# Two MLP layers of a decoder trunk: other orders of evictions, next weight units, X additions and X parts

## The diff under test

It has four parts.

1. In a step, VectorE does the evictions c21 and f1 before the low parts of the next units, and puts one X addition ahead of each of the first three. ScalarE squares the second relu row before it rounds unit 1 of the next step, and no longer after it.
2. At the head of `mlp`, c21 and f1 stand before the low parts of units 11 and 12, and ScalarE's second square before their high parts.
3. At the entries the X parts are made in another order. p1 is made with b11 and t1 in the first layer; b21 and p2 come ahead of product 7 (in layer 0 one pair at each of j = 4, 5, 6), and t2, b22, t3 behind product 7, in the order in which TensorE uses them. The slots and counts follow.
4. GpSimd makes the four differences `c3` of an entry (j < 4) in place of VectorE, in line with its first weight sums. VectorE keeps all square sums.

```diff
@@ constants @@
-X_COUNT = {"b11": lambda i: 2 * i + 1, "t1": lambda i: 2 * i + 2, "p1": lambda i: 9 + i,
-           "b21": lambda i: 13 + 5 * i, "p2": lambda i: 14 + 5 * i, "t2": lambda i: 15 + 5 * i,
-           "b22": lambda i: 16 + 5 * i, "t3": lambda i: 17 + 5 * i, "n4": lambda i: 33 + i}
-X_SLOT = {"p1": lambda i: i, "b21": lambda i: 4 + 5 * i, "p2": lambda i: 5 + 5 * i, "t2": lambda i: 6 + 5 * i,
-          "b22": lambda i: 7 + 5 * i, "t3": lambda i: 8 + 5 * i}
+PARTS_LATE = [(name, 3) for name in ("b21", "p2")] + [("t2", 2), ("t2", 3)] \
+    + [(name, i) for name in ("b22", "t3", "n4") for i in range(4)]
+PARTS = ([(name, i) for i in range(4) for name in ("b11", "p1", "t1")]
+         + [(name, i) for i in range(3) for name in ("b21", "p2")] + [("t2", 0), ("t2", 1)] + PARTS_LATE,
+         [(name, i) for i in range(4) for name in ("b11", "t1")] + [("p1", i) for i in range(4)]
+         + [(name, i) for i in range(3) for name in ("b21", "p2")] + [("t2", 0), ("t2", 1)] + PARTS_LATE)
+X_COUNT = tuple({part: n + 1 for n, part in enumerate(parts)} for parts in PARTS)
+X_SLOT = {part: n for n, part in enumerate(p for p in PARTS[1] if p[0] not in ("b11", "t1", "n4"))}
@@ GpSimd, weight_sums @@
+                def first(r):
+                    at = (1, 3, 5) if layer == 0 else (4, 5, 6)
+                    for j in range(KT - 1):
+                        if j < 4:
+                            k = X_ORDER[layer][j]
+                            read_wait(pool, f"oute{j}" if layer == 0 else f"outo{j}")
+                            pool.tensor_tensor(x_temp("c3", j), X[:, k, XW:2 * XW], X[:, k, 0:XW], ALU.subtract)\
+                                .then_inc(xs_temp, 1)
+                        if j == at[0]:
+                            s1(16)
+                        if j == at[1]:
+                            s2(0)
+                        if j == at[2]:
+                            s4(0)
+                            s3(4 * HG * layer + 3)
 
                 if layer == 0:
...
-                sums(0, None, 16, 4 * HG * layer + 3)
+                first(2 * layer + 1)
                 sums(8, 8, 32, 4 * HG * layer + 7)
@@ ScalarE, residual_mlp @@
-                        front(j)
+                        b11(j)
+                        if layer == 0:
+                            p1(j)
+                        t1(j)
...
-                    if j == KT - 2:
+                    if layer == 1 and j == KT - 2:
                         for i in range(4):
-                            rest(i)
+                            p1(i)
                         for i in range(3):
-                            pair(i)
+                            outer(i)
+                        sum_of("t2", 0)
+                        sum_of("t2", 1)
+                    if layer == 0 and j >= 4:
+                        for i in {4: (0,), 5: (1,), 6: (2,), 7: ()}[j]:
+                            outer(i)
+                        if j == KT - 2:
+                            sum_of("t2", 0)
+                            sum_of("t2", 1)
                 act.wait_ge(ssq_add, SSQ_N * (r - 1) + 6)
                 snapshot(layer, 0, 1)
-                pair(3)
+                outer(3)
+                sum_of("t2", 2)
+                sum_of("t2", 3)
+                for i in range(4):
+                    b22(i)
+                snapshot(layer, 1, 3)
+                for i in range(4):
+                    sum_of("t3", i)
                 up_hi(layer, 6, 6, 2, 16, 0)
-                snapshot(layer, 1, 3)
                 up_hi(layer, 7, 7, 3, 16, 0)
                 for i, (b, (_, lo, up)) in enumerate(zip(B_NORM, NSUM)):
                     act.wait_ge(sum_done, 3 * (r - 1) + i + 1)
@@ -1773,8 +1824,8 @@
                             down_hi(layer, j, 20 + j, m + AFTER[after], i * 32 + 64)
@@ ScalarE, mlp @@
+                    squared(1, i * 2 + 4)
                     following(1, "u7")
-                    squared(1, i * 2 + 4)
                     following(2, "d0")
...
                 squared(0, 1)
+                squared(1, 2)
                 up_hi(layer, 3, 11, AFTER["u5"], None, 4)
                 up_hi(layer, 4, 12, AFTER["u6"], None, 4)
-                squared(1, 2)
                 with act.Fori(0, HG - 2) as i:
                     step(i)
@@ VectorE, x_rests and residual_mlp @@
-                def front(i):
-                    tt(x_temp("c3", i), x(i, 1), x(i, 0), ALU.subtract).then_inc(xs_temp, 1)
-                    lo("b11", i, x(i, 0), g(i))
-                    lo("t1", i, x_temp("c3", i), g(i))
-
...
-                        front(j)
+                        b11(j)
+                        if layer == 0:
+                            p1(j)
+                        t1(j)
                     else:
...
-                    if j == KT - 2:
+                    if layer == 1 and j == KT - 2:
                         for i in range(4):
-                            rest(i)
+                            p1(i)
                         for i in range(3):
-                            pair(i)
-                pair(3)
+                            outer(i)
+                    if layer == 0 and 4 <= j < KT - 1:
+                        outer(j - 4)
+                sum_of("t2", 0)
+                sum_of("t2", 1)
+                outer(3)
+                sum_of("t2", 2)
+                sum_of("t2", 3)
+                for i in range(4):
+                    b22(i)
+                for i in range(4):
+                    sum_of("t3", i)
 
             def residual(r):
@@ VectorE, mlp @@
                     p5(n)
                     c22(m)
                     unit_lo(layer, 19, u + 12, down_source(3))
+                    c21(m, e)
+                    f1(m, e)
 
                     def following(j):
                         if not last:
...
+                    add(0)
                     following(0)
-                    c21(m, e)
+                    add(1)
                     following(1)
-                    f1(m, e)
-                    add(0)
-                    add(1)
+                    add(2)
                     following(2)
-                    add(2)
                     add(3)
                     following(3)
                     add(4)
...
                 up_lo(layer, 1, 9, 10)
                 c12(0, 0, 0)
                 up_lo(layer, 2, 10, 11)
                 p5(0)
                 c22(0)
+                c21(0, 0)
+                f1(0, 0)
                 up_lo(layer, 3, 11, 12)
                 up_lo(layer, 4, 12, 13)
-                c21(0, 0)
-                f1(0, 0)
                 with dve.Fori(0, HG - 2) as i:
                     step.loop(i, 1)
                     turn(i)
```

More of the change, by code:

```diff
@@ L402, in split_wait, with sq_base @@
             eng.wait_ge(w_ready, per + (n + 1))
+        def sq_base(r):
+            return KT + 4 + KT * (r - 1)
         def early(n):
@@ L644, in weight_sums, with s1, s2, s4 @@
             def weight_sums(layer):
-                def sums(units, earlier, raws, count):
+                def s1(raws):
                     pool.wait_ge(raw_in[layer][F1], raws)
-                    if earlier is not None:
-                        pool.wait_ge(u_ready[layer], earlier)
                     pool.tensor_tensor(W_SUM, W_A21, W_A22, ALU.add).then_inc(u_sum, 1)
+                def s2(units):
                     pool.wait_ge(u_ready[layer], units + 2)
                     pool.tensor_tensor(W_SUM, W_SUM, W_A11, ALU.subtract).then_inc(u_sum, 1)
+                def s4(units):
                     pool.wait_ge(u_ready[layer], units + 4)
                     pool.tensor_tensor(W_SUM, W_A12, W_SUM, ALU.subtract).then_inc(u_sum, 1)
+                def s3(count):
                     pool.wait_ge(u_sum, count)
                     pool.tensor_tensor(W_A11, W_A11, W_A21, ALU.subtract).then_inc(u_sum, 1)
+                def sums(units, earlier, raws, count):
+                    pool.wait_ge(u_ready[layer], earlier)
+                    s1(raws)
+                    s2(units)
+                    s4(units)
+                    s3(count)
+                def first(r):
[13 more added lines that the diff above has]
+                            s3(4 * HG * layer + 3)
                 if layer == 0:
@@ L1085, in segment @@
                         if wait:
-                            pe.wait_ge(xs_ready, X_PARTS * layer + X_COUNT[name](i))
+                            pe.wait_ge(xs_ready, X_PARTS * layer + X_COUNT[layer][name, i])
                         hi, lo = (xs(layer, name, i, part) for part in range(2))
@@ L1369, in residual_mlp @@
                 order = X_ORDER[layer]
-                front, rest, pair = x_split(r)
+                b11, p1, t1, outer, sum_of, b22 = x_split(r)
                 if layer == 0:
@@ L2513, in temps, with b11, p1, t1 @@
                     stt(c4, x(i + 4, 0), g(i + 4), c2, ALU.mult, ALU.subtract).then_inc(xs_temp, 1)
-                def rest(i):
```

(18 more changed lines are left out.)

30 lines of the change are left out of this document (15 added, 15 removed).

## The program it belongs to

```python
def channel_mixer(x, g_norm, w_up, w_down):
    h = jnp.square(jax.nn.relu(rmsnorm(x, g_norm) @ w_up))
    return h @ w_down
...
        yp = yp + channel_mixer(yp, norm_mlp[layer], w_up[layer], w_down[layer])
        ys = ys + channel_mixer(ys, norm_mlp[layer], w_up[layer], w_down[layer])
```

## Baseline

| | us |
|---|---|
| median of 3 runs | 2370.6 |
| lowest and highest run | 2364.07, 2377.54 |
| the profiled execution, by its own time | 2380.95 |
| its span, first to last instruction | 2379.2 |

### One profiled run, no edit

One profiled execution on the slowest core, in us unless ns is written; L12 is line 12 of the kernel. 1 busy time (PEld: TensorE's weight loads), 2 busy tenths in 40 slices (PEclk: granted clock), 3 DMA queues, 4 the chain that ended last, 5 costly groups with the idle time before them and its releaser, 6 DMA issues.

```text
span 2379.2 us, 34746 instructions
## 1 busy us (share of the span) xinstructions
PE 2249.2 (95%) x13598; PEld 2174.5 (91%) x13598; DVE 1437.1 (60%) x1946; ACT 808.0 (34%) x1115; POOL 187.8 (8%) x167
## 2 busy tenths in 40 slices
PE   8999999988999999999999999998999999999997
PEld 8998888978999999999988998998999999999996
DVE  8776674765555555555557765675555555555555
ACT  5223631552222222222225555352222222222224
POOL 0000000001100111011000000011011101110101
PEclk9999998999999999999999999999999999999999
DMA  4334323411111111111121111101111111111112
GB/s 166 107 102 121 100 80 115 148 35 50 35 37 51 53 35 35 53 53 35 35 69 45 43 47 40 50 19 37 51 53 35 35 53 53 35 35 53 53 35 74
DMA packets 59124, 140.58 MB, mean 59 GB/s; under 512 B 6416, under 2 KB 30640, under 8 KB 59056
## 3 DMA queue, kind: packets, MB, share of 16 engines
q1 hardware_dynamic: 52720, 121.84, 16.2%
q0 software_dynamic: 3888, 14.16, 1.9%
q10 hardware_dynamic: 2448, 3.64, 0.4%
HBM read 120.62 MB, written 18.99 MB: 59 GB/s over the span
## 4 chain that ended last, share of the span: by engine, by line
PE 68%; DVE 12%; DMA 7%; issue 6%; ACT 4%; POOL 2%; SPq 1%; DVEq 0%; ACTq 0%; POOLq 0%
PE acc L681 48%; PE ms L1089 9%; DMA WR<-in_w_mlp 6%; PE acc L1089 5%; DVE TT L1903 3%; DVE WL L1903 3%; PE ms L681 2%; ACT WH L1297 2%; POOL cst L650 2%; DVE TT L1906 1%; DVE XL L1906 1%; PE acc L930 1%; SPq L599 1%; DVE X L1903 1%; DVE HB L1906 1%
## 5 line engine op out<-in xcount | busy, mean ns | idle before, releaser
L681 PE MATMUL acc<-HH,WH 128*128 128x352 f32 x1536 | 516.8, 336 | 80.2 <-DVE TT L1906 72.8
L1903 DVE TENSOR_TENSOR X<-X,acc 128x1056 f32<-128x1056 f32 (+1 forms) x288 | 342.8, 1191 | 341.4 <-PE acc L681 341.4
L681 PE MATMUL acc<-HL,WH 128*128 128x352 f32 x1536 | 510.7, 332 | 0.0
L681 PE MATMUL acc<-HH,WL 128*128 128x352 f32 x1536 | 509.1, 331 | 0.0
L1903 DVE TENSOR_TENSOR WL<-WR,WH 128x512 fp32r<-128x512 f32 (+1 forms) x339 | 256.2, 764 | 299.3 <-ACT WH L1297 274.9
L681 PEld LDWEIGHTS acc<-HH,WH 128*128 128x128 f32 x1536 | 300.6, 196 | 90.9 <-DVE TT L1906 81.5
L681 PE MATMUL acc<-XH,WH 128*128 128x352 f32 x1072 | 358.3, 334 | 11.9 <-ACT XP L1498 2.5
L681 PE MATMUL acc<-XL,WH 128*128 128x352 f32 x1072 | 348.0, 325 | 0.0
L681 PE MATMUL acc<-XH,WL 128*128 128x352 f32 x1048 | 340.9, 325 | 0.0
L681 PEld LDWEIGHTS acc<-HL,WH 128*128 128x128 f32 x1536 | 300.7, 196 | 1.3
L681 PEld LDWEIGHTS acc<-HH,WL 128*128 128x128 f32 x1536 | 300.3, 195 | 0.0
(11 more groups left out here) (407 smaller groups left out, 3480.8 us busy)
## 6 DMA issues: line engine op xcount, KB each, us to landing
WR<-in_w_mlp SPq DMA_DIRECT2D x128, 512.0 KB, 3.6
WR<-in_w_stream POOLq DMA_DIRECT2D x27, 512.0 KB, 4.6
WR<-in_w_stream SPq DMA_DIRECT2D x24, 512.0 KB, 3.6
X<-in_x_t SPq DMA_DIRECT2D x8, 528.0 KB, 9.4
LA<-in_x_t SPq DMA_DIRECT2D x24, 176.0 KB, 2.5
xz_scratch<-LA SPq DMA_DIRECT2D x24, 176.0 KB, 1.8
X<-xz_scratch SPq DMA_DIRECT2D x8, 528.0 KB, 6.3
out_y_t<-X SPq DMA_DIRECT2D x12, 352.0 KB, 2.4
```

The lines of the kernel that those rows point to most:

```text
L681: return pe.matmul(out, lhs, rhs, start=start, stop=stop)
L1903: return dve.tensor_tensor(out, a, b, op)
```

## Timing with the edit

The kernel now needs 4.5% less time.

| | before | after |
|---|---|---|
| median, us | 2372.69 (4 runs) | 2263.12 (4 runs) |
| lowest and highest run | 2364.07, 2377.54 | 2261.55, 2269.82 |
| profiled execution | 2380.95 | 2263.22 |
| its span | 2379.2 | 2261.4 |
| mean granted clock | 0.970 | 0.989 |

The ratio is 0.9547, with a 95% interval of 0.9513 to 0.9582: 4.5% faster. The prediction was 2270, in a range of 2252 to 2299. In the file after the change the helpers have moved: L681 is L715, L1089 is L1123, L1903 is L1954, L1906 is L1957, and ScalarE's L1297, L1364, L1750 are L1326, L1398, L1801; L1796 is the square.

The account below looks back on a forecast made before the run. TensorE, 95% busy, was the bound, held by 30 stalls on VectorE's late f1 and the clock drops behind them. Steps' gain 105 less entries' loss 2 gave 103 us; between 2278 and 2268 by base, 2270 was taken, range 2252 to 2299.

Parts of the forecast that it names:

- U: In a step, the end of the up segments, when TensorE starts down product 0; zero point for predicted times.
- Rival (b): In the steps, product 1 waits for something besides f1: no gain, 2370 us, chance 0.04.
- (c): In the steps, X additions stand behind low parts hanging on a late load: slower, 2415 us, chance 0.03.
- (a): In the steps, the clock still falls or an X addition becomes a short wait: 2298 us, chance 0.12.
- The size of part 1: In the MLP steps, removing the stall at product 1 and the half-clock stretches gains 105 us together.
- The margin of 0.1 us a step: In each step, a possible further saving of 0.1 us without TensorE's restart, left out of the sum.
- The waits were paid twice: In the steps, most stalls also lowered TensorE's clock: 48.39 us a step instead of 46.86.
- The entries: At both layers' entries together, a gain of 1.6 less 3.0 for half-clock stretches: a loss of 1.4, say 2 us.
- The chain on the second up: At the MLP head, squares, GpSimd's sum, roundings and a snapshot hold t1 until 8.2 us after the first up.
- the half-clock stretch behind t1: At each entry, slow matmuls following the idle time at the second up, counted once, 1.5 us each.
- The charge: At the entries, GpSimd's eight differences disturb VectorE by 0.2 us each, at most 6 us in all.
- The base: Whole kernel: profiled execution 10 us above the median, so 2278 or 2268 us depending on why; 2270 taken.

Follow-up runs that it names:

- e1: Kernel before the change with only the step reorder (c21, f1 and ScalarE's square early, X additions between low parts): 2258.48 us, ratio 0.9525.
- e2: Changed kernel with the steps back in their old order, keeping the head, entry and GpSimd changes: 2370.29 us, ratio 0.999.
- e5: Changed kernel with c21 and f1 in each step behind unit 0's low part but ahead of unit 1's: 2273.90 us, ratio 0.9587.
- e6: Changed kernel with the first X additions again behind the low parts of units 0 and 1, c21 and f1 early: 2275.17 us, ratio 0.9584.
- c_after: The changed kernel timed again, unaltered, on the same chip as three follow-up kernels: 2263.46 us, ratio 0.955.
- e4: Changed kernel with head order unit 11, c21, f1, unit 12 on VectorE and ScalarE's old order there: 2251.92 us, ratio 0.948.
- e9: Changed kernel with the four c3 differences of each entry made by VectorE again, not GpSimd: 2266.92 us, ratio 0.9567.
- e10: Kernel before with the step reorder and VectorE head order unit 11, c21, f1, unit 12, without entry and GpSimd changes: 2257.68 us, ratio 0.9523.
- e3: Changed kernel with the old head order: c21 and f1 behind units 11 and 12, second square behind their high parts: 2259.66 us, ratio 0.9516.
- e7: e4 with ScalarE's snapshot 2 moved ahead of its four n4 X parts: 2253.60 us, ratio 0.9495.

## Afterwards

### Why the prediction was right, step by step

**Product 1 waits for f1, and f1 for its place in the queue.** Shown: e1 has all the gain, e2 none, and e5, with one low part ahead of f1, gives back a part (10.4 us). Each time worked out from U stands in the trace of after: f1's relu ends at U + 0.71 (said 0.8), add(0) runs U + 3.1 to 4.3 (3.1 to 4.3), following(0) ends at 4.9 (5.0), add(1) at 7.2 (7.2), following(1) runs 7.2 to 7.9 (7.2 to 7.9), squared(1) ends at 2.4 (2.5), and GpSimd's second sum starts at 7.9 (8). Rival (b), that product 1 waits for something else, is out, and so is (c): no addition was late. e6 shows that the place that (a) and (c) name is the next to give way: with both low parts ahead of the additions these do become a wait.

**The size of part 1.** Predicted 105 us, measured 111.9 in e1. The margin of 0.1 us a step that the prediction left out is there and is larger: a step of e1 takes 44.21 us, not 44.42, and 28 x 0.21 = 5.9 of the 6.9 us. The last 1.0 was not followed up.

**The waits were paid twice.** The clock over the loops went from 0.97 and 0.98 to 1.00, as said; rival (a) is out.

**The entries.** The chain on the second up was predicted as 8.2 us from the first up's end: it took 504.90 - 496.9 = 8.0, with TensorE idle for over 4 us, behind GpSimd's sum. t1 was to come 1.8 us earlier in layer 0 and 0.2 later in layer 1; it came 2.7 and 1.0 us earlier, each beside the stretches of before. The first entry's gap is 4.8 us (said about 5), the second's is gone. Mis-sized is the half-clock stretch behind t1: 1.5 us each, taken from the 48.39 - 46.86 of a step. The ones in this execution cost 2.7 and 2.2. In c_after, where the gap is the same 4.36 us, the one of layer 0 cost 1.4, so the size varies from one execution to the next. Missed altogether is that a step of after takes 44.29 us where one of e1 takes 44.21, 30 x 0.087 = 2.6 us (last section). The loops agree with both: those of e4, which have no half-clock stretch, are 1.3 us longer than e1's, 15 x 0.087, and those of after 4.0 and 3.5. The errors cancel, by luck: beside e1 the entries of after give 3.6 + 1.4 and its loops lose 4.0 + 3.5, together -2.5 us. The prediction said -2, and the medians of e1 and of after, not taken side by side, say about -5.

**GpSimd beside VectorE.** The charge was 0.2 us for each difference, at most 6 us in all. VectorE's rows near the first entry in the changed kernel, and GpSimd's:

```profile
448.51 1.61 DVE L1957 SCALAR_TENSOR_TENSOR XL<-X,par,XH 128x352 fp32r<-128x352 f32 x1
450.05 0.57 DVE L1957 SCALAR_TENSOR_TENSOR XZ<-HB,par,HL 128x352 fp32r<-128x352 f32 x1
...
447.26 0.95 POOL L682 TENSOR_TENSOR HB<-X 128x352 f32<-128x352 f32 x1 [4.13 <-DVE X L1954]
448.17 1.58 POOL L659 TENSOR_TENSOR cst<-cst,WR 128x512 f32<-128x512 f32 x1
```

A low part of 0.57 us took 1.61 beside GpSimd's sum of 1.58. By the Trainium skill, page "SBUF — State Buffer", section "Who interferes with whom", a VectorE instruction with two SBUF inputs contends with a GpSimd instruction that reads SBUF. The trace agrees, nearly to a full block: a low part of 0.57 us that began only when the sum was done, at 449.75, would end at 450.32, and this one ended at 450.12. And yet e9 shows that for this kernel it is worth nothing: VectorE's queue is not what the entry's end hangs on.

**The base.** The profiled execution of before lay 10 us above its median. The prediction left open whether these were half-clock stretches. They were: the part of the program ahead of the first entry's gap had a clock of 0.95 and took 9.6 us more than in after, with 0.98, and the executions of e1 and e4 show that such a difference comes without a change to that part. Against the medians the change gave 109.6 us: the steps' 111.9 less some 2 to 5 for the entries and the slower step. Of the 7 us by which 2270 lies high, the margin of a step explains 28 x (44.42 - 44.29) = 3.6; the rest is within the spread of the medians. The forecast's own range was given as 2254 to 2288; its bounds (a gain of 10 or a loss of 8 beside 105, and either base) make 2256 to 2284, and the measured time lies in both.

**Still open.** A load that lands late was not tried, so the price of rival (c) stands as argued.

### What to carry to other kernels

On an engine with an in-order queue, put the instruction that frees the bottleneck's buffer ahead of every one that hangs on a transfer or on a third engine, and work out for the displaced ones when each is wanted; here part 1 is the whole gain. The nearest run to the move of c21 and f1 alone is e6, which keeps 97 of the 109 us that c_after gains; that move by itself was not run. Where a chain of several engines leads to a wait, start the longest branch first: f1 ahead of unit 11 cost 3 us of idle time and some of the clock in each layer; f1 behind unit 11 and ahead of unit 12 was the best of the three orders. A gain at an entry that ends in front of another engine's chain is worth nothing until that chain is shortened; that it is then worth something, e4 beside e10 suggests and does not prove.

### What the runs showed that was not expected

- How long the clock stays down does not follow from the length of the gap alone. The gap of 4.36 us at t1 was followed by 20 slow matmuls in layer 0 of after and 17 in layer 1, but by 10 and 19 in c_after. The one of 4.84 us ahead of p1 came with a clock of 0.50 for 3.4 us in after and 6.8 us in e3. In e3 the gap of 2.8 us at b11 came with no slow matmul, and the one of 3.5 us with 3.4 us at 0.50 (these, too, from start to start). Of the 14 full steps of layer 0 in before, with stalls of about 2.4 us, 9 took over 48.1 us and 5 took 46.7 to 47.0. The waits in e5 and e6, all but one at most 0.3 us, left the loop's clock at 1.00.
- The front part differs by 10 us between the executions of before and after, with a mean clock of 0.95 or 0.98, and by 14 us between before and e1, where it is the same program. So differences of a few us between single executions say nothing of a change.
- TensorE's pace in the down products, from start to start with the clock at 1.00, is either 160.0 or 161.1 ns. The kernels without a wait in their loops keep one pace throughout: 160.0 in e1 and e10, 161.1 in after, c_after, e3, e4 and e7 to e9, on three chips. A whole step of 276 matmuls, without a stall in it, in e10 and then in e3:

```profile
613.74:657.95 44.21, 44.21 (x278) 44.21 (x277) 25.20 (x32) 12.44 (x19) 5.17 (x4) 1.00 0.15 48
```

```profile
610.10:654.40 44.30, 44.30 (x279) 44.30 (x277) 25.19 (x32) 12.43 (x19) 5.17 (x4) 1.00 0.14 48
```

In the kernels with a wait in the steps both paces stand in one execution. By the last 72 matmuls of each step's down products, layer 0 of before has 7 steps at 160.0 and 7 at 161.0 to 161.1, and e2, e5 and e6 are mixed as well. So the pace is not fixed by the parts of the change: before, which has none of them, shows both, and so do e5 and e6, which have parts 2 to 4. A kernel without waits keeps the pace that it has; what sets it stays open.
